# One layer step on one core: how the first pair of experts and the sorted token rows are made, how semaphores are cleared, and how the last norm is cut up

## The edit

Pair 0's inputs `Xg` are made directly by a product of h with the one-hot matrix of pair 0's positions (`Wsel` before its weights are put in), so `Sel` and the first rows of `Xr` by product fall away. All six row blocks are read back, each into its own buffer, issued together, and turned after pair 0's down products; GpSimd waits, pair by pair, only for the blocks that it may touch. The semaphores are cleared by one instruction for the whole range. The final stage adds, squares and sums chunk by chunk, in one block, and stores in four pieces.

```diff
--- before.py
+++ after.py
@@ -227,16 +227,16 @@
 
         XW = ROWS + SLOTS
         Xr = moe(KC * XW).rearrange("p (c r) -> p c r", c=KC)
-        Xs = [moe(D) for _ in range(2)]
+        Xs = [moe(D) for _ in range(ROW_TILES)]
         Xg = moe(KC * P).rearrange("p (c j s) -> p c j s", c=KC, j=2)
-        Sel = moe(TILES * P).rearrange("p (t r) -> p t r", t=TILES)
         Wsel = moe(TILES * P).rearrange("p (t j s) -> p t j s", t=TILES, j=2)
         WselT = moe(T)
         sil, hid = moe(DE), moe(DE)
         hidT = moe(FC * P).rearrange("p (f j s) -> p f j s", f=FC, j=2)
         yg = moe(D)
         here = moe(N_EXP), moe(N_EXP), moe(N_EXP)
-        now, row1, row2 = (moe(TILES * N_EXP).rearrange("p (t e) -> p t e", t=TILES) for _ in range(3))
+        now, row1, row2 = (WselT[:, k * TILES * N_EXP:(k + 1) * TILES * N_EXP].rearrange("p (t e) -> p t e", t=TILES)
+                           for k in range(3))
         at1, at2, far = moe(TILES), moe(TILES), moe(TILES)
 
         pos3 = posm[:, :].rearrange("p (t e) -> p t e", t=TILES)
@@ -247,8 +247,9 @@
             with nc.Block() as block:
                 @block.sync
                 def _(sp):
-                    for s in block_sems:
-                        sp.sem_clear(s)
+                    numbers = [s.num for s in block_sems]
+                    assert max(numbers) - min(numbers) + 1 == len(numbers)
+                    sp.sem_clear(range(min(numbers), max(numbers) + 1))
 
         class Lane:
 
@@ -1563,31 +1564,31 @@
                 def _(pe):
                     mm = nc.tensor.matmul
 
-                    def first_rows():
-
-                        pe.wait_ge(sem("sel_ready"), 1)
+                    def first_pair():
+
+                        pe.wait_ge(sem("slots_found"), 1)
                         for half, (b, name) in enumerate(((bA, "xd_a_filled"), (bB, "xd_b_filled"))):
                             for c in range(4):
                                 for t in range(TILES):
                                     last = mm(b[:, c * P:(c + 1) * P], h2tok[:, t, (4 * half + c) * P:(4 * half + c + 1) * P],
-                                              Sel[:, t, :], start=(t == 0), stop=(t == TILES - 1))
+                                              Wsel[:, t, :, :].rearrange(js), start=(t == 0), stop=(t == TILES - 1))
                             last.then_inc(sem(name), 1)
 
-                    def other_rows():
-
-                        emptied_a(pe, 0, A_UP)
-                        emptied_b(pe, 0, B_UP)
-                        for t in range(1, ROW_TILES):
-                            pe.wait_ge(sem(f"rows_loaded{t % 2}"), 16 * ((t + 1) // 2))
+                    def all_rows():
+
+                        emptied_a(pe, 0, A_DOWN)
+                        emptied_b(pe, 0, B_DOWN)
+                        for t in range(ROW_TILES):
+                            pe.wait_ge(sem(f"rows_loaded{t}"), 16)
                             for half, (b, full, done) in enumerate(((bA, "xd_a_filled", "xd_a_emptied"),
                                                                     (bB, "xd_b_filled", "xd_b_emptied"))):
-                                pe.wait_ge(sem(done), t)
+                                pe.wait_ge(sem(done), t + 1)
                                 for c in range(4):
                                     last = nc.tensor.transpose(b[:, c * P:(c + 1) * P],
-                                                               Xs[t % 2][:, (4 * half + c) * P:(4 * half + c + 1) * P], ident)
+                                                               Xs[t][:, (4 * half + c) * P:(4 * half + c + 1) * P], ident)
                                 last.then_inc(sem(full), 1)
-                        pe.wait_ge(sem("xd_a_emptied"), ROW_TILES)
-                        pe.wait_ge(sem("xd_b_emptied"), ROW_TILES)
+                        pe.wait_ge(sem("xd_a_emptied"), ROW_TILES + 1)
+                        pe.wait_ge(sem("xd_b_emptied"), ROW_TILES + 1)
 
                     def loaded(i, m, j):
 
@@ -1597,10 +1598,14 @@
                             pe.wait_ge(sem(f"unit{2 * m + j}"), i * 16)
 
                     def up(i):
-                        pe.wait_ge(sem("xg_ready"), i * 2 + 2)
+                        if isinstance(i, int) and i == 0:
+                            pe.wait_ge(sem("xd_a_emptied"), 1)
+                            pe.wait_ge(sem("xd_b_emptied"), 1)
+                        else:
+                            pe.wait_ge(sem("xg_ready"), i * 2)
                         for m, b in ((1, bB), (0, bA)):
                             if isinstance(i, int) and i == 0:
-                                pe.wait_ge(sem("xd_b_emptied" if m else "xd_a_emptied"), 1)
+                                pass
                             elif m:
                                 emptied_b(pe, i - 1, B_DOWN)
                             else:
@@ -1654,12 +1659,12 @@
                         turn_weights(i)
                         down(i)
 
-                    first_rows()
+                    first_pair()
                     up(0)
-                    other_rows()
                     turn_hidden(0)
                     turn_weights(0)
                     down(0)
+                    all_rows()
                     pairs(pe, pair)
                     emptied_a(pe, LAST, A_DOWN)
                     emptied_b(pe, LAST, B_DOWN)
@@ -1672,6 +1677,15 @@
                     tt, ts, stt = v.tensor_tensor, v.tensor_scalar, v.scalar_tensor_tensor
                     count, upto, start = here
 
+                    def find_slots(i):
+                        pair = bass.ds(i * 2, 2)
+                        iota = ck("iota", SLOTS)[:, None, :].to_broadcast([P, 2, SLOTS])
+                        for t in range(TILES):
+                            ins = v.tensor_tensor(Wsel[:, t, :, :], iota,
+                                                  pos3[:, t, pair][:, :, None].to_broadcast([P, 2, SLOTS]), ALU.is_equal)
+                        ins.then_inc(sem("slots_found"), 1)
+
+                    find_slots(0)
                     L.step(ts(now, pos3, float(SLOTS), None, ALU.is_lt), hold=False)
                     L.step(ts(count, left[:, :], float(SLOTS), 0.0, ALU.min, ALU.max))
                     L.step(stt(now, pos3, 0.0, now, ALU.is_ge, ALU.mult), hold=False)
@@ -1691,32 +1705,24 @@
                     L.step(ts(at2, at2, -1.0, NOWHERE, ALU.mult, ALU.add))
                     L.step(tt(far, at1, at2, ALU.is_equal))
                     L.step(stt(at2, far, NOWHERE, at2, ALU.mult, ALU.add))
-                    for t in range(TILES):
-                        L.step(ts(Sel[:, t, :], ck("iota", P), at1[:, t:t + 1], None, ALU.is_equal), hold=t == TILES - 1)
-                    for t in range(TILES):
-                        ins = stt(Sel[:, t, :], ck("iota", P), at2[:, t:t + 1], Sel[:, t, :], ALU.is_equal, ALU.add)
-                        if t < TILES - 1:
-                            L.step(ins, hold=False)
-                        else:
-                            L.sig(ins, "sel_ready", hold=False)
                     rows2 = rows_i[:, :].rearrange("p (k t) -> p k t", k=TOP_K)
                     L.sig(v.tensor_copy(rows2[:, 0, :], at1), "rows_ready", hold=False)
                     L.sig(v.tensor_copy(rows2[:, 1, :], at2), "rows_ready", hold=False)
 
                     def rows(t):
-                        dve.wait_ge(sem("xd_b_filled"), t + 1)
+                        dve.wait_ge(sem("xd_b_filled"), t + 2)
                         v.tensor_copy(Xr[:, 4:8, t * P:(t + 1) * P], bB[:, :].rearrange("p (c r) -> p c r", c=4))\
                             .then_inc(sem("xd_b_emptied"), 1)
 
                     def body(i):
                         pair = bass.ds(i * 2, 2)
-                        if not (isinstance(i, int) and i == 0):
+                        if isinstance(i, int) and i == 0:
+                            dve.wait_ge(sem("xd_b_filled"), 1)
+                            v.tensor_copy(Xg[:, 4:8, :, :], bB[:, :].rearrange("p (c j s) -> p c j s", c=4, j=2))\
+                                .then_inc(sem("xd_b_emptied"), 1)
+                        else:
                             full_a(dve, i - 1, A_WT)
-                        iota = ck("iota", SLOTS)[:, None, :].to_broadcast([P, 2, SLOTS])
-                        for t in range(TILES):
-                            ins = v.tensor_tensor(Wsel[:, t, :, :], iota,
-                                                  pos3[:, t, pair][:, :, None].to_broadcast([P, 2, SLOTS]), ALU.is_equal)
-                        ins.then_inc(sem("slots_found"), 1)
+                            find_slots(i)
                         dve.wait_ge(sem("slots_found"), i + 1)
                         for t in range(TILES):
                             ins = v.tensor_tensor(Wsel[:, t, :, :], Wsel[:, t, :, :],
@@ -1725,16 +1731,14 @@
                         full_b(dve, i, B_UP)
```

(70 more changed lines are left out.)

## What the kernel has to compute

```
y = sum over the token's 2 experts e of  weight_e * ( (silu(h @ w1[e]) * (h @ w3[e])) @ w2[e] )
x = x + mod5 * y                       # end of each layer
out = x * rsqrt(mean(x*x) + eps) * g   # once, after both layers
```

## The kernel as it stood

| what | value |
|---|---|
| time, median of 3 | 2097.41 us (2096.85 to 2101.65) |
| the profiled execution's own time | 2096.43 us |
| its span in the trace | 2094.7 us |
| PE busy | 1768.7 us (84%) |
| DVE, ACT, POOL busy | 615.4, 316.2, 179.2 us |
| weights, DMA queue q1 | 45216 packets, 513.50 MB |
| rows and small loads, DMA queue q10 | 3600 packets, 7.28 MB |
| one unit of expert weights | 2048.0 KB, 16.9 us to landing (median of 200) |
| one block of rows read back | 512.0 KB, 4.9 us to landing (median of 10) |

### Profiler output for the unedited kernel

One profiled execution on the slowest core, in us unless ns is written; L12 is line 12 of the kernel. 1 busy time (PEld: TensorE's weight loads), 2 busy tenths in 40 slices (PEclk: granted clock), 3 DMA queues, 4 the chain that ended last, 5 costly groups with the idle time before them and its releaser, 6 DMA issues. The chain is left out here.

```text
span 2094.7 us, 28522 instructions
## 1 busy us (share of the span) xinstructions
PE 1768.7 (84%) x11226; PEld 971.5 (46%) x11226; DVE 615.4 (29%) x1565; ACT 316.2 (15%) x701; POOL 179.2 (9%) x280
## 2 busy tenths in 40 slices
PE   6998866886699999999589987769866999999994
PEld 3555555654343444344245555656443444334442
DVE  3034566554111110111121437674521111011102
ACT  1021243113100000000011123331210000000001
POOL 0002022200100000000000121122010000000000
PEclk8999889997799999999889998999968999999997
DMA  8562000023889999999776320000437999999993
GB/s 316 210 229 106 29 2 1 16 74 150 328 355 428 427 426 428 427 427 426 304 280 237 145 96 16 2 2 31 186 147 294 427 427 426 427 426 428 426 427 132
DMA packets 50648, 528.47 MB, mean 252 GB/s; under 512 B 5872, under 2 KB 7920, under 8 KB 15344
## 3 DMA queue, kind: packets, MB, share of 16 engines
q1 hardware_dynamic: 45216, 513.50, 59.5%
q10 hardware_dynamic: 3600, 7.28, 1.0%
q0 software_dynamic: 1728, 6.29, 0.7%
HBM read 512.37 MB, written 14.68 MB: 252 GB/s over the span
## 5 line engine op out<-in xcount | busy, mean ns | idle before, releaser
L1612 PE MATMUL bank<-arena 128*64 128x512 f32 x2048 | 472.0, 614 | 54.1 <-DMA arena<-in_exp_w 46.5
L1612 PEld LDWEIGHTS bank<-arena 128*64 128x64 f32 x2048 | 162.2, 140 | 357.4 <-issue 349.4
L490 PE MATMUL bank<-arena 128*128 128x385 f32 x704 | 240.0, 498 | 3.4 <-ACT arena L931 3.4
L1645 PE MATMUL bank<-arena 128*64 128x512 f32 x1024 | 226.8, 595 | 1.1 <-DVE arena L1732 1.1
L1727 DVE TENSOR_TENSOR arena<-arena,bank 128x512 f32<-128x512 f32 x32 | 22.0, 688 | 578.7 <-ACT arena L1757 578.7
L892 POOL TENSOR_TENSOR arena<-arena,const 128x256 f32<-128x256 f32 x168 | 123.8, 761 | 694.7 <-DVE arena L1236 563.9
L1619 PE MATMUL bank<-arena 128*128 128x384 f32 (+2 forms) x768 | 179.9, 384 | 1.4 <-ACT arena L1767 1.4
L490 PEld LDWEIGHTS bank<-arena 128*128 128x128 f32 x704 | 134.3, 194 | 94.5 <-issue 8.6
L1619 PEld LDWEIGHTS bank<-arena 128*128 128x128 f32 x768 | 120.9, 191 | 58.0 <-issue 24.3
L1645 PEld LDWEIGHTS bank<-arena 128*64 128x64 f32 x1024 | 70.8, 135 | 134.4 <-issue 134.4
L1799 POOL COPY arena<-arena 128x512 f32 x64 | 39.4, 616 | 855.6 <-PE bank L1612 769.4
(11 more groups left out here) (279 smaller groups left out, 1752.2 us busy)
## 6 DMA issues: line engine op xcount, KB each, us to landing
arena<-in_exp_w SPq DMA_DIRECT2D x200, 2048.0 KB, 16.9
arena<-in_w_mod SPq DMA_DIRECT2D x48, 1024.0 KB, 5.8
arena<-in_w_in SPq DMA_DIRECT2D x22, 1024.0 KB, 8.6
xrows<-arena SPq DMA_DIRECT2D x24, 256.0 KB, 3.8
arena<-in_w_out SPq DMA_DIRECT2D x8, 768.0 KB, 4.2
arena<-xrows ACTq DMA_DIRECT2D x10, 512.0 KB, 4.9
const<-in_const SPq DMA_DIRECT2D x1, 2245.5 KB, 11.1
arena<-in_w_rest SPq DMA_DIRECT2D x2, 1024.0 KB, 4.8
```

Of the source, the lines that this page charges most:

```text
L490: last = mm(b[:, 0:W - 2], w[:, c, j * P:(j + 1) * P], hT[:, c, 1:W - 1], start=(c == 0), stop=(c == KC - 1))
L1612: last = mm(b[HALF[j], :], Xg[:, c, j, :], unit[2 * m + j][:, c * DE:(c + 1) * DE], start=(c == 0), stop=(c == KC - 1))
L1645: last = mm(b[HALF[j], :], hidT[:, f_, j, :], unit[4 + j][:, lo:lo + 512], start=(f_ == 0), stop=(f_ == FC - 1))
```

## Timing with the edit

New time over old: 0.976, so faster.

The changed kernel takes 2049.05 us (median of 4, 2048.36 to 2049.36), the kernel before 2099.1 us beside it: ratio 0.976, 95% interval 0.9747 to 0.9774. The forecast was 2049 us. The profiled execution took 2049.11 us, its span is 2047.3 us.

What follows compares the result with a forecast made beforehand. The DMA queues, at 427 GB/s, were taken to bound the kernel inside the pairs. Savings of 30 (rounds), 10 (clears behind them) and 8.5 us (end), about 49, gave 2049 us, range 2026 to 2061.

Steps and rivals of the forecast that it cites:

- Bound: Inside the pairs the DMA queues bound the kernel at 427 GB/s; a round shortens only if its weight stream begins earlier.
- Clears: Four clears between blocks, 5.62 us idle each; one instruction leaves under 1 us: about 4.9 us each, 19 to 20.
- First pair: Round start: first products wait about 0.8 us, not 5.1, GpSimd's copy goes; pair 0's up products about 7 us earlier.
- Rows: Row loads beside weights land late, near 560 to 572; stream 15 us ahead a layer, front clear included, 30 for two.
- Place of the turning: In a round, the down products and the load of w2 no longer wait for rows; no size of its own.
- End: Program end: chunkwise adds, squares and sums overlap, about 7 us; last store a quarter as large, about 1.5; some 8.5.
- The way to the other side: All rows wait behind 12 MB of weights, pair 1 starts 30 us later than 583 per layer: 2110 us; slower 0.02.

## Looking back

### Why the prediction was right

The main cause of the 50 us: time was taken away in which the DMA engines, that bound the kernel at 427 GB/s, had nothing to do. Each of the three parts of the change was timed alone: one instruction for the clears 20.8 us (13 to 28), the new round start 19.3 us (15 to 24), the chunkwise end 10.1 us (6.7 to 13.4); 50.2 together against 50.4 for the whole, a match closer than these intervals allow to be claimed. In the round the time without DMA work before the long stream fell from 18.2 and 19.1 us (layer 0 and layer 1) to 8.7 and 8.1, some 20 us, which is what the new round start gave alone.

**Bound.** That a round is bound by its stream of weights, and gets shorter only where the stream begins earlier or where something outside it goes, held. From 584 to 1000 us both kernels move 426 GB/s; the holes in the DMA engines' work at the start of the first round fell from 14 us and part of another 4 to about 7.

**Clears.** I took 4.9 us for each of four. Ahead of a round the idle time fell from 5.62 to 1.62 us, 4.0; behind the last round, in the run with the clears alone, by 5.6. Stage by stage that run gained 9.4 and 9.1 us a layer. The term was right in sum, with less at the front and more behind than I had put.

**First pair.** I took 7 us for products that wait only for positions and for the copy that goes. Pair 0's up products now start 9.2 us after the round's first instruction and did 16.9 before: 7.7.

**Rows.** I took 15 us a layer for the earlier stream, the clear ahead of it included, because row loads issued near 536 would crawl beside the weights, the last block landing near 560 to 572. The runs give 13.7: half of the round's 19.3, and 4.0 for the clear. The rate was right and the course of things wrong, so that the term came out this close is in part luck. A run with the silu of pair 0 moved ahead of the row loads showed the rate: rows and weights take turns packet for packet (235 to 236 in 10 us), a packet of rows a quarter as large. In the changed kernel the scatter of the rows already ran beside weights and landed 18 us after its last issue instead of 9; the loads were issued at 547.6 and not 536. ScalarE's silu stood behind them, 11.4 us late. TensorE then stood still for 12.85 us, at half its clock at the end, and w2 of the next pair was requested at 564.4, when the rows had all but landed. So no row block was late, and pair 1 started at 574.9 us, just past the 562 to 573 that I gave. Two errors went against each other: a wait that I had not seen, and a contention that this wait kept away. From the round's first instruction to pair 1 the gain is 6.3 us in layer 0 and 7.3 in layer 1; the pairs behind are 0.9 and 2.5 us shorter than with the clears changed alone.

**What the wait was worth.** Taking the silu out from behind the row loads made the kernel slower (2061.2 us), since w2 then was requested 10 us earlier and rows shared the engines with it: pair 1 started 54.9 us after pair 0 and not 48.6, and the DMA engines then stood still from 569 to 584 (share 0.03). With w2 held until the rows had landed as well, it was 43.8 us, and the kernel took 2040.8 us. The time without DMA work at the start of the two rounds was 16.8 us in the changed kernel, 30.7 with the silu ahead, and 10.3 with w2 held too.

**Place of the turning.** With the rows turned ahead of the down products, as before the change, and all else new, the kernel took 2061.8 us, about 13 more. I had named this ("no longer wait for rows") without a number. It carries most of the round's 19 us in this order of things; the parts of the round depend on one another, so this isn't a sum.

**End.** I took 8.5 us. The two traces show 30.1 us from the first add to the end before and 19.8 after, 10.3. From the first add to the end of the sums it is 9.4 us and was 17.0, 7.6 where I took 7; from the last scaled chunk to the end it is 2.8 us and was 5.6, so the store in four pieces gave 2.8 where I took 1.5.

**The way to the other side**, rows so late that pair 1 starts 30 us later than before, didn't come. The run with the silu ahead went the way of it and still started pair 1 only 6 us later, counted from pair 0, than the changed kernel. The 2110 us given for this way do not follow from it: 30 us in each layer on 2097, less 10 for the clears behind the rounds and 8.5 for the end, make 2139.

What stays open: the two mixers, which the change leaves alone, differ by up to 5.5 us between profiles (layer 1's took 498.0 to 503.5 us), so a time read from the start of the program is known no better than that, and distances within a round are used here; why the scatter's end is so slow beside weights (in the changed kernel the last 0.2 MB took from 537 to 547 us, 64 packets of it beside 291 of weights, so not in turns) was not tested; and the rows were not tried on a path that does without the DRAM scatter.

### What to carry to other kernels

When a stream of transfers bounds a kernel, look for the stretches in which the DMA engines are idle and ask which engine's step releases the next request; all that this change gained was there, or outside the stream, and the time without DMA work went with the times of four variants of the same round. Small packets that shared DMA engines with large ones got a share by packets here and not by need: keep a short urgent transfer away from large ones that could wait, if need be by holding those back. And before a wait is removed, see what it was keeping apart: here an accidental delay of 11 us protected the rows, and removing it alone cost 12 us (over both layers).

### What the runs showed of the hardware

- In the run with the silu ahead of the row loads, two DMA queues with work shared the engines one packet to one packet (236 to 235 in 10 us), at 14.4 KB and 3.5 KB each, so 80.6% and 20.6% of the engines' time.
- Six indirect stores of rows landed 9 us after the last issue in the kernel before, where the weights' queue was nearly empty from 532 us on, and 18 us after it in the changed kernel, beside weights.
- With some 80 semaphores cleared one by one between two blocks the round's first instruction started after 5.62 us of idle time, with one instruction for all after 1.62 us.
- In the changed kernel's stall of 12.85 us TensorE's granted clock fell to 0.50 (1.2 of 2.4 GHz), and the 32 down products behind it took 9.27 us where they took 7.09 at full clock.
